# FFN 1: the first product of the second pair from the unnormed split, its banks scaled afterwards; sums and weights ahead of the remainders of T2 and T3; six squares on ScalarE

**Profile.** The page is one execution under the profiler, slowest core; times in us unless marked ns, Lnnn a source line. Parts: engine busy times, 40 slices in busy tenths (PEclk is TensorE's granted clock), DMA queues, the critical chain, the costliest instruction groups (busy, mean ns, idle before and its releaser), DMA issues.

```text
span 1691.4 us, 25097 instructions
## 1 busy us (share of the span) xinstructions
PE 1673.6 (99%) x8387; PEld 1373.2 (81%) x8387; DVE 1113.0 (66%) x1578; ACT 726.7 (43%) x1378; POOL 571.0 (34%) x475
## 2 busy tenths in 40 slices
PE   9899999999999999999999999999999999999999
PEld 7688888888888888888767787888888888888887
DVE  7965555555489688558888844985555555569654
ACT  5533333333344465243378823543333333334442
POOL 1554444555130134012167522255444444310000
PEclk9899999999999999999999999999999999999999
DMA  7243222222684533120100223122333222484434
GB/s 225 48 140 111 101 93 105 93 93 106 234 285 145 177 93 101 62 76 25 38 2 2 64 75 124 52 100 106 110 120 108 103 93 104 174 292 148 147 96 165
DMA packets 101790, 191.73 MB, mean 113 GB/s; under 512 B 11539, under 2 KB 14068, under 8 KB 101708
## 3 DMA queue, kind: packets, MB, share of 16 engines
q1 hardware_dynamic: 100624, 188.50, 32.8%
q0 software_dynamic: 848, 2.10, 0.9%
q10 hardware_dynamic: 236, 0.06, 0.0%
HBM read 139.76 MB, written 50.86 MB: 113 GB/s over the span
## 4 chain that ended last, share of the span: by engine, by line
PE 93%; DVE 2%; ACT 1%; issue 0%; DVEq 0%; ACTq 0%
PE ps L61 29%; PE ps L62 29%; PE ps L63 29%; PE ps L1925 1%; PE ps L1832 1%; PE ps L1962 1%; PE ps L1910 1%; PE ps L1822 1%; ACT Pg L2038 0%; DVE ring L561 0%; PE ps L1977 0%; DVE A_T L2157 0%; DVE loT L411 0%; PE ps L1878 0%; PE ps L1948 0%
## 5 line engine op out<-in xcount | busy, mean ns | idle before, releaser
L561 DVE TENSOR_TENSOR ring<-w_raw,ring 128x512 fp32r<-128x512 f32 x240 | 237.7, 1005 | 222.5 <-ACT ring L556 222.3
L61 PE MATMUL ps<-hiT,ring 128*128 128x512 f32 x672 | 262.6, 391 | 5.1 <-DVE ring L561 5.1
L63 PE MATMUL ps<-hiT,ring 128*128 128x512 f32 x672 | 262.2, 390 | 0.0
L62 PE MATMUL ps<-loT,ring 128*128 128x512 f32 x640 | 249.7, 390 | 0.0
L61 PE MATMUL ps<-down_ring 128*128 128x512 f32 x616 | 239.6, 389 | 0.0
L62 PE MATMUL ps<-down_ring 128*128 128x512 f32 x616 | 239.6, 389 | 0.0
L63 PE MATMUL ps<-down_ring 128*128 128x512 f32 x616 | 239.6, 389 | 0.0
L61 PE MATMUL ps<-hiB,ring 128*128 128x512 f32 x576 | 226.0, 392 | 3.6 <-DVE ring L561 2.3
L63 PE MATMUL ps<-hiB,ring 128*128 128x512 f32 x576 | 224.6, 390 | 0.0
L556 ACT ACTIVATE ring<-w_raw 128x512 fp32r<-128x512 f32 x240 | 150.5, 628 | 168.6 <-PE ps L63 166.7
L951 ACT ACTIVATE down_ring<-down_raw 128x512 fp32r<-128x512 f32 x176 | 108.7, 629 | 224.9 <-DMA down_raw<-act_dram 184.8
(11 more groups left out here) (298 smaller groups left out, 3019.8 us busy)
## 6 DMA issues: line engine op xcount, KB each, us to landing
down_raw<-act_dram SPq DMA_DIRECT2D x154, 256.0 KB, 2.6
w_raw<-in_w_gate SPq DMA_DIRECT2D x88, 256.0 KB, 3.0
w_raw<-in_w_up SPq DMA_DIRECT2D x88, 256.0 KB, 3.2
act_dram<-actT SPq DMA_DIRECT2D x88, 256.0 KB, 2.0
act_dram<-act SPq DMA_DIRECT2D x66, 256.0 KB, 2.0
wd<-in_w_down SPq DMA_DIRECT2D x44, 256.0 KB, 4.8
wd_mirrored<-in_w_down SPq DMA_DIRECT2D x33, 256.0 KB, 4.4
p_raw<-in_w_proj SPq DMA_DIRECT2D x15, 512.0 KB, 3.6
```

Source lines behind the costliest of these rows:

```text
L61: nc.tensor.matmul(out, w_hi, x_hi, start=first, stop=False, skip_group_check=resumed)
L62: nc.tensor.matmul(out, w_hi, x_lo, start=False, stop=False, skip_group_check=resumed)
L63: return nc.tensor.matmul(out, w_lo, x_hi, start=False, stop=last, skip_group_check=resumed)
L561: nc.vector.tensor_tensor(ring[:, e % RING, 1, :], op_source(e), ring[:, e % RING, 0, :].bitcast(F32), ALU.subtract).then_inc(op_ready, 1)
```

**Timings so far.**

| what | value |
|---|---|
| median of 3 runs | 1692.84 us (1692.55 to 1693.5) |
| profiled execution | 1693.3 us, span 1691.4 us |
| busy share: PE, DVE, ACT, POOL | 99%, 66%, 43%, 34% |
| 50 to 75 us: busy of PE, DVE, ACT, POOL; granted clock | 21.18, 23.78, 15.88, 17.54 us; 0.93 |
| 75 to 100 us: the same | 21.36, 21.02, 9.69, 7.67 us; 0.86 |
| 100 to 125 us: the same | 25.00, 16.68, 8.84, 16.74 us; 1.00 |

**Task.**

```python
def rmsnorm(x, g):
    x32 = x.astype(jnp.float32)
    y = x32 * lax.rsqrt(jnp.mean(x32 * x32, axis=-1, keepdims=True) + EPS)
    return (y * g.astype(jnp.float32)).astype(x.dtype)

def swiglu(x, w_gate, w_up, w_down):
    return (jax.nn.silu(x @ w_gate) * (x @ w_up)) @ w_down
...
        x = x + 0.5 * swiglu(rmsnorm(x, ffn1_norm[l]), ffn1_w_gate[l], ffn1_w_up[l], ffn1_w_down[l])
        ... # mixing: sliding-window attention, gated linear attention, attention to memory
        x = x + 0.5 * swiglu(rmsnorm(x, ffn2_norm[l]), ffn2_w_gate[l], ffn2_w_up[l], ffn2_w_down[l])
```

**Change tried.** In FFN 1 alone, P1 of pair 1 (e = 0 and 1) takes the split of B11 without the norm, which is still there from the head, and VectorE multiplies the two banks of P1 by the norm afterwards (scale_again); ScalarE's two copies out of these banks wait for that. The normed B11 goes to a place of its own (16 KB), and its split, needed from pair 2 on, is made in pair 1 behind T4's. GpSimd's sums of the activations of pair 0 write over that place and so wait for the split. In VectorE's order the weights' remainders 2 and 3 move ahead of the sum T2, 4 and 5 and the first of the scalings ahead of the remainder of T2, and T3's remainder moves into pair 1, behind add_y. On ScalarE the weights' high part 1 moves behind the head's SiLUs, and 2 and 3 ahead of T2's. Of the squares of the second half of the tokens ScalarE makes six and GpSimd two, instead of four and four.

```diff
--- before.py
+++ after.py
@@ -44,10 +44,10 @@
 RING, DOWN_RING, LEAD = 7, 10, 5
 OPS = 2 * len(PRODUCTS)
 HEAD_PARTS = ("B11", "B21", "B12", "B22", "T1", "T2", "T3", "T4")
-SPLIT_ORDER = (HEAD_PARTS[:4] + ("B11n",) + HEAD_PARTS[4:], HEAD_PARTS)
-POOL_SQUARES = range(4)
+SPLIT_ORDER = (HEAD_PARTS + ("B11n",), HEAD_PARTS)
+POOL_SQUARES = range(2)
 IDENT_PIECE = 3
-POOL_SQUARED = 4
+POOL_SQUARED = 2
 UNITS = [(q, x) for q in ("11", "21", "12", "22") for x in range(2)]
 HEAD_GROUPS = 4 * len(HEAD_PARTS) // 2
 DOWN_STEPS = PAIRS * len(DOWN_PRODUCTS)
@@ -126,6 +126,7 @@
             los[f]["B22"] = place(24 * KB, (f"loB22_head{f}", [P, KK, HALF], F32R))[0]
             his[f]["B12"], los[f]["B12"] = his[f][("T4", "T2")[f]], his[f]["T3"]
         his[0]["B11n"], los[0]["B11n"] = his[0]["B11"], los[0]["B11"]
+        raws[0]["T1"] = place(16 * KB, ("rawT1_normed", [P, KK, HALF], F32))[0]
         raws[1]["T1"] = place(112 * KB, ("rawT1_first", [P, KK, HALF], F32))[0]
         ring8 = place(196 * KB, ("ring8", [P, 2, HALF], F32R))[0]
         ring, w_raw = place(144 * KB, ("ring", [P, RING, 2, HALF], F32R), ("w_raw", [P, 2, 4, HALF], F32))
@@ -346,12 +347,20 @@
             dve.wait_ge(prod_done, u + 1)
             nc.vector.tensor_tensor(bank, bank, rstd[:, 0:HALF], ALU.mult).then_inc(first_scaled, 1)
 
+        def scale_again(dve, x):
+
+            bank = ps[:, BANK_X[x], :]
+            dve.wait_ge(prod_done, Base(0).prod + OPS + 1 + x)
+            nc.vector.tensor_tensor(bank, bank, rstd[:, 0:HALF], ALU.mult).then_inc(first_scaled, 1)
+
         def prep_norm(dve, f, h, m):
 
             at, by = scaled_x(f, m, h), rstd[:, h * HALF:(h + 1) * HALF]
             if m == (KK if f == 0 and h == 0 else 0):
                 dve.wait_ge(rstd_ready, NHALF * 2 * f + h + 1)
             x_in_place(dve, f, h, m)
+            if f == 0 and h == 0 and m < KK:
+                dve.wait_ge(x_normed, x_normed_count(f, 1, KT - 1))
             nc.vector.scalar_tensor_tensor(out=at, in0=part(xT, m, h), scalar=gains[:, 2 * f, m:m + 1], in1=by,
                                            op0=ALU.mult, op1=ALU.mult).then_inc(x_normed, 1)
 
@@ -393,7 +402,7 @@
             else:
                 act.wait_ge(part_added[r], f * KK + j + 1)
             if r == "B11n":
-                act.wait_ge(prod_done, 4)
+                act.wait_ge(prod_done, Base(f).prod + OPS + 2)
             if r in (("T3", "T4"), ("T2", "T3"))[f]:
                 act.wait_ge(prod_done, Base(f).head_prod + HEAD_PARTS.index("B12") * 4 + 4)
             nc.scalar.activation(part_hi_of(f, r, j), part_source(f, r, j), ACT.Copy).then_inc(part_hi, 1)
@@ -402,8 +411,6 @@
             dve.wait_ge(part_hi, part_count(f, r, j))
             if r == "T2":
                 dve.wait_ge(part_ready, part_count(f, "T1", j))
-            if r == "T1" and f == 0:
-                dve.wait_ge(part_ready, part_count(f, "B11n", j))
             if r == "B22":
                 dve.wait_ge(x_normed, x_normed_count(f, 1, KT - 1))
                 if f == 1:
@@ -599,6 +606,8 @@
             for c, (name, out_, a, b_) in enumerate((("T1", actT1, act12, act11), ("T2", actT2, act22, actT1),
                                                      ("T3", actT3, act22, act12), ("T4", actT4, act21, actT2))):
                 wait(pool, acted, 4 * n + 4)
+                if f == 0 and isinstance(i, int) and i == 0:
+                    pool.wait_ge(part_ready, part_count(f, "B11n", KK - 1))
                 wait(pool, act_stored[name], 16 * n)
                 if name == "T2":
                     wait(pool, act_t, 4 * n + 1)
@@ -635,7 +644,9 @@
                         bank = (BANK_X if name in ("P1", "P6", "P7", "P4") else BANK_Y)[x]
                         for k in range(KK):
                             if first and x == 0:
-                                pe.wait_ge(part_ready, part_count(f, "B11n" if (f, r) == (0, "B11") else r, k))
+                                pe.wait_ge(part_ready, part_count(f, r, k))
+                            if f == 0 and first and x == 0 and name == "P3":
+                                pe.wait_ge(part_ready, part_count(f, "B11n", k))
                             kc = slice(k * P, (k + 1) * P)
                             mm = split_product(nc, ps[:, bank, :], ring[:, e % RING, 0, kc], ring[:, e % RING, 1, kc],
                                                part_hi_of(f, r, k), part_lo_of(f, r, k),
@@ -659,15 +670,20 @@
             hi("B12")
             hi("B22")
             if f == 0:
-                ops(0, 1)
-                hi("B11n")
+                ops(0)
             head_silu(act, f, 0, 0, G11)
             head_silu(act, f, 0, 1, G21)
+            if f == 0:
+                ops(1)
             hi("T1")
             if f:
                 ops(0, 1)
-            hi("T2")
-            ops(2, 3, 4)
+                hi("T2")
+                ops(2, 3, 4)
+            else:
+                ops(2, 3)
+                hi("T2")
+                ops(4)
             hi("T3")
 
         def ffn_scalar(act, f):
@@ -678,6 +694,8 @@
                 if dst is G22 and isinstance(i, int) and i == 1:
                     free = 4
                 wait(act, prod_done, b.prod + OPS * i + done)
+                if f == 0 and isinstance(i, int) and i == 1 and done <= 2:
+                    act.wait_ge(first_scaled, 4 + done)
                 wait(act, acted, 4 * (n - 1) + free)
                 nc.scalar.activation(dst[:], ps[:, BANK_X[x], :], ACT.Copy).then_inc(copied, 1)
 
@@ -724,6 +742,9 @@
                         head_silu(act, f, 1, 1, G22)
                         for j in range(KK):
                             split_hi(act, f, "T4", j)
+                        if f == 0:
+                            for j in range(KK):
+                                split_hi(act, f, "B11n", j)
                     evict(i, s)
                     op(i, s, last)
                 silu(i, G12, 5)
@@ -754,28 +775,30 @@
                 prep_norm(dve, f, 1, KK + j)
             lo("B22")
             if f == 0:
-                ops(0, 1)
+                ops(0)
                 for j in range(KK):
                     prep_norm(dve, f, 0, j)
+                ops(1)
             sums(sum_t1)
-            if f == 0:
-                lo("B11n")
             head_gated(dve, f, 0, 0, G11, act11)
             head_gated(dve, f, 0, 1, G21, act21)
             sums(sum_t3)
             lo("T1")
-            if f:
+            if f == 0:
+                ops(2, 3)
+                sums(sum_t2)
+                ops(4, 5)
+                scale_again(dve, 0)
+                lo("T2")
+                scale_again(dve, 1)
+                ops(6)
+            else:
                 ops(0, 1)
-            sums(sum_t2)
-            if f:
+                sums(sum_t2)
                 ops(2, 3)
                 lo("T2")
                 ops(*range(4, LEAD + EARLY))
-            else:
-                ops(*range(2, LEAD + 1))
-                lo("T2")
-                ops(LEAD + 1)
-            lo("T3")
+                lo("T3")
 
         EARLY = 2
 
@@ -828,15 +851,19 @@
                 for s in range(OPS):
                     evict(i, s)
                     if first and s == 5:
+                        if f == 0:
+                            for j in range(KK):
+                                split_lo(dve, f, "T3", j)
                         for j in range(KK):
                             sum_t4(dve, f, j)
                         head_gated(dve, f, 1, 0, G12, act12)
                         head_gated(dve, f, 1, 1, G22, act22)
                     if not first or s >= EARLY:
                         op(i, s, last)
-                    if first and s == 6:
-                        for j in range(KK):
-                            split_lo(dve, f, "T4", j)
+                    if first and s == 6 - (f == 0):
+                        for r in ("T4", "B11n") if f == 0 else ("T4",):
+                            for j in range(KK):
+                                split_lo(dve, f, r, j)
                 add_y(i, 0, 13, G12, 3)
                 add_y(i, 1, 14, U12, 4)
                 gated(i, act12, U12[:], G12, 6, 4, None, 3)
@@ -2547,9 +2574,10 @@
             nc.scalar.activation(bias_row[:], ps[0:SWA_HEADS, BANK_BIAS, 0:ROW], ACT.Copy).then_inc(bias_row_ready, 1)
             ops(0, 4, 5)
             rstd_copy(act, 0)
+            square(2, 1)
             for j in range(2):
                 split_hi(act, 0, "B21", j)
-            for m in range(4, KT):
+            for m in range(3, KT):
                 square(m, 1)
             for j in range(2, KK):
                 split_hi(act, 0, "B21", j)
```

**Outcome.** New time over old: 1.0032, so close to no change.

The change made the kernel slower: 1698.49 us (median of 7 runs, 1697.8 to 1699.02) against 1693.22 us for the kernel before beside it. The ratio is 1.0032 with an interval of 1.002 to 1.0044, some 5.3 us. The profiled span grew from 1691.4 to 1696.6 us.

A forecast was written before the change was run, and what follows sets the result against it. TensorE, 99% busy, could win only its waits before e2 and e4, set by VectorE's queue. 3.6 us less work plus 3.2 us of idling minus some 4.5 us gives 2.3 us: 1690.5 us forecast, 1684.5 to 1695.5.

The forecast's parts named there:

- have slack: Pair 1: the later split of B11 and the later activation sums were said to have room to spare; no size given.
- the strongest way to the other side: GpSimd's held sums delay stores and weight loads, pair 2 waits some 6 us: 1697 us; chance of slower 0.14.
- 3.6 us less work: VectorE ahead of add_y: remainders of B11 (2.49 us) and T3 (2.48 us) go, two scalings of about 0.68 us come.
- net gain of 2.3 us: VectorE ahead of add_y: about 3.6 us less work plus 3.2 us of former idling, minus some 4.5 us.
- Its warning: TensorE, pair 1: a wait vanishing at e2 only lengthens the one at e4, unless add_y comes earlier.
- 4.5 us of new waits and of sharing: VectorE ahead of add_y: some 4.5 us lost to idling before weight 1, at weights 4 and 5, and to GpSimd.
- The stand of some 2 us at weights 4 and 5: VectorE behind the sum T2: expected to stand some 2 us, as weights 4 and 5 need GpSimd's later-starting sums.
- GpSimd to be starved: GpSimd's two sums for P5 lasted 11.23 us beside an unpaused VectorE; weights 4 and 5 need them.
- they fit into idle time: ScalarE: the squares were said to fit into its idle time; no size given.

The follow-up runs named there:

- e12: Not a run: a group of matmuls on TensorE near the end of pair 1; it waits 1.05 us in the changed kernel, where TensorE had no wait before.

**Why the prediction was wrong.**

**The slowdown: a buffer taken at the cost of another's writer.** The prediction said that the later split of the normed block B11 and the later sums T1 to T4 of pair 0's activations, which GpSimd makes, "have slack". That step failed, and it is the main cause of the outcome, 1698.49 us where 1690.5 were forecast. The normed B11 was put where these sums are written, so GpSimd may not start them until B11 has been split, and that split was put behind T4's in VectorE's queue. The sums started at 93.0 us instead of 83.4. The hold alone, put into the kernel before with no other part of the change but the earlier remainder of T4, took 1698.46 us against 1693.31, as much as the whole change costs. With the change whole but the split of B11 moved ahead of the sum T4, the sums started at 87.1 us and the time was 1694.16 us (ratio 1.0007, not told from 1).

**How the hold reaches TensorE: two paths, both through the weight loads.** The DMA queue issued in program order here, and the reloads of the weight blocks for pair 2 stand behind the stores of the held sums; the first went out at 100.05 us instead of 90.69. The page DMA: Bandwidth & Descriptors of the Trainium skill says, in the section Anatomy of one DMA — SWDGE (gpsimd) path, that a DMA engine does not wait on semaphores and that any such wait is done by the issuing sequencer before dispatch. The section is on DMAs that GpSimd issues, and here SyncE issues them; this trace agrees for these too, with the four stores issued over 5.19 us from 94.34 us, at the pace of GpSimd's sums, and the reloads right behind them. The second path is VectorE: its product act11 of pair 1 (SiLU of gate by up) overwrites what pair 0's sum T1 reads, so it cannot start before T1 is done. With the hold alone VectorE stopped for 7.30 us there; with the change only 1.64 us of the delay, to 94.51 us from 85.19, is this stop, and the rest is the remainders of T4 and B11 that now stand ahead of act11. The weight remainders behind it, which free the blocks for the reloads, came late, and beside GpSimd's sums the row of five took 5.28 us; the add_y behind that row released TensorE's group e12 1.05 us late. With the reloads ahead of the stores in the changed kernel, the second path alone kept all but the first of them late, and the time was 1697.7 us (three of eight runs near 1695.5, so what this saves is not well known). In the kernel before with T1 free and T2 to T4 held, the first path alone cost 2.4 us (1695.51). With both cut it cost nothing (1693.24), though three sums still started some 6.5 us late. The late blocks then held ScalarE for 9.66 us, through it VectorE for 4.57 us, and through its add_y TensorE, for 2.92 us at the last group of pair 1, which then ran for 3.5 us at half the clock.

**The path was named and then taken to have slack.** The prediction named half of this as the strongest way to the other side: stores and the weight loads behind them delayed and pair 2 waiting some 6 us, at 1697 us, with a chance of 0.14 for slower. It did not name the path by VectorE, and the waits came in the main at the end of pair 1, so that 1697 lies so near is in part luck. It gave no reason for the slack. The timelines of before gave one for doubt: the reloads went out from 90.69 us, directly behind the last store, and GpSimd then stood 8.77 us until one of them landed. How much slack there was only the runs show: with the first reload 5.0 us later (the split of B11 earlier) the time was 1.0 us longer, not told from none, with 7.6 us (T2 to T4 held) 2.4 us, and with 9.4 us (the change) 5.3 us; these kernels differ in more than that, so it is no price list.

**The gain at P5: the work went, the time did not.** P5's first group in pair 1 (e4) starts when VectorE has run add_y, which reads P2's bank. The prediction had 3.6 us less work on VectorE ahead of add_y and a net gain of 2.3 us; e4 started 1.02 us earlier (77.62 us against 78.64). Its warning held that a shorter wait at the third group (e2) only lengthens the one at e4: 2.32 us became 0.90, and 5.14 became 7.93. From weight 0's remainder to add_y VectorE took 34.90 us before (42.96 to 77.86) and 34.82 us after (42.02 to 76.84). The 3.6 us less work and 3.2 us less on weights 2 to 5 (1.28 + 1.73 + 0.69 us against 3.40 + 3.47) were there, but VectorE's sums of blocks T1 and T3 took 4.69 + 5.02 us instead of 2.48 us each, which is 4.75 us more, and the idle times 3.01 + 1.22 + 0.87 us instead of 2.03 + 1.22, 1.85 us more. So the term that failed here is the "4.5 us of new waits and of sharing": it measured 5.10 us of waits and, net, 1.58 us of sharing (4.75 less the 3.17 us on weights 2 to 5), 6.7 us in all, and the gain of 2.3 us became 0.1. The stand of some 2 us at weights 4 and 5 did come (1.22 + 0.87 us), but not for its reason: GpSimd's sums for them were done at 56.31 us, and ScalarE wrote T2's high parts ahead of weight 4's, until 67.5 us. In the sharing the sides were changed: the prediction looked for GpSimd to be starved behind VectorE's row of sums, as in the kernel before, where two of its operations lasted 11.23 us. With the change its two took 1.40 and 1.30 us and VectorE paid. The page SBUF — State Buffer of the Trainium skill says, in the section Who interferes with whom, that a VectorE instruction with two SBUF inputs contends with a GpSimd instruction that reads SBUF, and that the order of issue decides which of them is blocked; the sums at about 1.2 us each beside GpSimd and 0.62 us without agree. What gave GpSimd its turn here is not shown.

**The 1.02 us that e4 did gain have another source than the sum named.** Of the squares (six on ScalarE, two on GpSimd) the prediction said only that they fit into idle time. With the squares alone changed (one run), weight 0's remainder came 1.03 us earlier, and with the whole change 0.94 us; the rest of VectorE's order brought 0.08 us. Alone it brought nothing at the end: the remainder of T2 took 4.64 instead of 2.48 us beside GpSimd, and e4 started at 78.74 us.

**What to carry to other kernels.**

Before a buffer is reused, ask what its usual writer feeds: follow the hold through every queue that is served in order behind it, the DMA queue as well as the engines, up to the next load that somebody waits for. One late store can delay loads that have nothing to do with it, and cutting one of two paths can show little (a median of 1697.7 us of 1698.5 here) where cutting both shows all (1693.24 us, as without the hold). Work taken off one engine's queue is gained only if neither new waits nor another engine that shares with it move into the room: here 3.6 us less work on VectorE gave 0.1 us.

**What the runs showed that was not expected.**

Which of VectorE and GpSimd pays turned with the starting order. In the kernel before two GpSimd sums lasted 11.23 us while VectorE ran a row of sums and remainders at 0.62 us each; with the change GpSimd's took 1.3 to 1.7 us and VectorE's rows of four 4.69 and 5.02 us. With the squares alone changed, two GpSimd sums lasted 13.53 us from 48.85 us, again behind an unbroken row. In these two kernels the sums ended within VectorE's next pause, of 1.22 us (from 63.30 and 61.22 us). No run here isolates what lets GpSimd in; a pause of 3.01 us on VectorE stood ahead of the row where it got in.
